# Attention denominators: reciprocal on VectorE in place of Ln and Exp on ScalarE

## The edit

`quotient` leaves ScalarE's program. `divided` on VectorE now waits for the call's last item itself, takes two reciprocals of 64 x 256 from PSUM into `RD`, and then multiplies as before.

```diff
-        def quotient(ci):
-            q.wait_ge(s_ao, CALL_END[ci])
-            q.wait_ge(s_aob, ci)
-            for h in range(2):
-                rows, den = slice(h * 64, h * 64 + 64), slice(64 - h * 64, 128 - h * 64)
-                ins = act(RD[rows, :], PS[4 + ci % 2][den, h * 256:(h + 1) * 256], AF.Ln)
-            ins.then_inc(s_ard, 1)
-            q.wait_ge(s_ard, 2 * ci + 1)
-            act(RD, RD, AF.Exp, scale=-1.0).then_inc(s_ard, 1)
...
         def attention(n0, n1):
...
-                if n - 2 >= n0 and ITEMS[n - 2][3]:
-                    quotient(ITEMS[n - 2][0])
                 if n in NORMS_AT:
                     qk_rs(NORMS_AT[n])
-            quotient(ITEMS[n1 - 1][0])
...
         def divided(ci):
             j, c = CALLS[ci]
-            q.wait_ge(s_ard, 2 * ci + 2)
+            q.wait_ge(s_ao, CALL_END[ci])
+            q.wait_ge(s_aob, ci)
+            for h in range(2):
+                rows, den = slice(h * 64, h * 64 + 64), slice(64 - h * 64, 128 - h * 64)
+                ins = e.reciprocal(out=RD[rows, :], in_=PS[4 + ci % 2][den, h * 256:(h + 1) * 256])
+            ins.then_inc(s_ard, 1)
+            q.wait_ge(s_ard, ci + 1)
```

## The computation

```python
s_all = concatenate([s_loc.reshape(...), s_ctx], axis=-1)   # local window + context keys
p = jax.nn.softmax(s_all, axis=-1).astype(v.dtype)
o = einsum('brqkc..', p_loc, v) + einsum('brqp..', p_ctx, v_ctx)
# beside it: conv -> gates -> linear_scan forward and backward -> h_f + h_b, times gelu
y = concatenate([o, y_b], axis=-1) @ w_out
```

## Where the time went without the edit

| | |
|---|---|
| time, median of 3 runs | 1358.85 us (1357.23 to 1362.21) |
| profiled execution, its own time | 1363.25 us |
| its span (slowest core; all cores 1352.9 to 1361.4) | 1361.4 us |
| TensorE busy | 1222.2 us (90%) |
| VectorE busy | 555.5 us (41%) |
| ScalarE busy | 421.5 us (31%) |
| chain that ended last: TensorE / DMA / VectorE / ScalarE | 79% / 7% / 5% / 4% |

### Its profile

One profiled execution on the slowest core, in us unless ns is written; L12 is line 12 of the kernel. 1 busy time (PEld: TensorE's weight loads), 2 busy tenths in 40 slices (PEclk: granted clock), 3 DMA queues, 4 the chain that ended last, 5 costly groups with the idle time before them and its releaser, 6 DMA issues.

```text
span 1361.4 us, 17426 instructions; the slowest of 8 cores (1352.9 to 1361.4 us)
## 1 busy us (share of the span) xinstructions
PE 1222.2 (90%) x6414; PEld 564.6 (41%) x6414; DVE 555.5 (41%) x843; ACT 421.5 (31%) x602; POOL 106.1 (8%) x162
## 2 busy tenths in 40 slices
PE   0596999999688578999899999999998999999999
PEld 0242444444243234444344444444444544444444
DVE  0232421236865463545343544445454243432111
ACT  2351111136675865521111233111133245111100
POOL 1200000002301010011000000100000000100000
PEclk9997999999798689999999999999998999999999
DMA  9899755606332439359996304999523513995011
GB/s 175 170 162 169 112 94 92 114 1 105 78 65 45 82 68 165 62 81 168 170 172 106 62 1 73 165 168 170 109 44 125 93 23 55 160 172 102 9 62 55
DMA packets 27938, 139.75 MB, mean 103 GB/s; under 512 B 5072, under 2 KB 5328, under 8 KB 15952
## 3 DMA queue, kind: packets, MB, share of 16 engines
q0 software_dynamic: 22096, 121.12, 53.2%
q1 hardware_dynamic: 5760, 17.52, 3.7%
HBM read 251.33 MB, written 8.40 MB: 191 GB/s over the span
## 4 chain that ended last, share of the span: by engine, by line
PE 79%; DMA 7%; DVE 5%; ACT 4%; issue 3%; POOL 1%; DVEq 0%; ACTq 0%; POOLq 0%; SPq 0%
PE pp L371 43%; PE pp L446 22%; DMA RING<-wgu 4%; PE pp L470 4%; DMA RING<-wada 3%; PE pp L713 2%; ACT SCR L775 2%; PE pp L531 1%; PE pp L606 1%; ACT H L775 1%; PE pp L591 1%; DVE WD L1007 1%; ACT WD L775 1%; PE pp L401 1%; PE pp L594 1%
## 5 line engine op out<-in xcount | busy, mean ns | idle before, releaser
L371 PE MATMUL pp<-H,RING 128*128 128x512 bf16 x2944 | 651.1, 383 | 36.6 <-DMA RING<-wgu 20.6
L371 PEld LDWEIGHTS pp<-H,RING 128*128 128x128 bf16 x2944 | 288.4, 99 | 389.5 <-issue 54.5
L775 ACT ACTIVATE SCR<-pp 128x512 f32<-128x512 f32 (+2 forms) x230 | 154.3, 673 | 547.3 <-PE pp L371 486.4
L446 PE MATMUL pp<-HID,WD 128*128 128x512 bf16 x1408 | 306.3, 379 | 0.0
L1007 DVE TENSOR_TENSOR HID<-SCR,pp 128x512 bf16<-128x512 f32 x176 | 120.9, 687 | 358.3 <-PE pp L371 357.6
L446 PEld LDWEIGHTS pp<-HID,WD 128*128 128x128 bf16 x1408 | 137.1, 98 | 164.3
L1010 DVE SCALAR_TENSOR_TENSOR X<-pp,COEF,X 128x512 f32<-128x512 f32 x96 | 72.1, 751 | 220.7 <-PE pp L446 191.2
L775 ACT ACTIVATE SCR<-X 128x512 bf16<-128x512 f32 (+1 forms) x96 | 58.8, 625 | 221.2 <-DVE X L1010 192.8
L1010 DVE SCALAR_TENSOR_TENSOR SCR<-RING,SCF,SCR 128x512 f32<-128x512 bf16 x133 | 99.6, 749 | 8.7 <-DVE SCR L1014 0.5
L1007 DVE TENSOR_TENSOR SCR<-X,SCR 128x512 f32<-128x512 f32 x96 | 62.2, 685 | 31.3 <-ACT SCR L775 31.2
L775 ACT ACTIVATE H<-SCR,MOD,COEF 128x512 bf16<-128x512 f32 x96 | 71.7, 804 | 7.3 <-DVE SCR L1007 7.2
(11 more groups left out here) (95 smaller groups left out, 617.6 us busy)
## 6 DMA issues: line engine op xcount, KB each, us to landing
RING<-wgu POOLq DMA_DIRECT2D x44, 1024.0 KB, 17.7
RING<-wada POOLq DMA_DIRECT2D x36, 1024.0 KB, 12.1
WD<-wdn POOLq DMA_DIRECT2D x44, 512.0 KB, 24.0
RING<-win POOLq DMA_DIRECT2D x5, 1024.0 KB, 9.0
X<-xin SPq DMA_DIRECT2D x2, 2048.0 KB, 13.3
RING<-wout POOLq DMA_DIRECT2D x4, 1024.0 KB, 10.0
yout<-X SPq DMA_DIRECT2D x16, 256.0 KB, 2.0
RING<-btab POOLq DMA_DIRECT2D x4, 896.0 KB, 9.0
```

Of the source, the lines that this page charges most:

```text
L371: ins = e.matmul(out, wv[:, k, cols], H[:, k, tk(t)], start=k == 0, stop=k == 7)
L446: ins = e.matmul(PS[4 + g % 2], WD[:, f, d * 128:(d + 1) * 128], HID[:, f, tk(t)], start=f == 0, stop=f == NF - 1)
L775: return e.activation(out=out, in_=in_, func=func, **kw)
```

## Expected

No engine was taken as full in the attention; what ends last there is often VectorE, in fixed order. 13 us lost against 4 to 8 us won made about 7 us: 1366 us, range 1356 to 1376.

## Measured

Slower: a run takes 2.1% more time than it did.

The changed kernel takes 1385.37 us as the median of 6 runs, the kernel before beside it 1360.72 us; the ratio is 1.0211, with a 95% interval of 1.0165 to 1.0257. It is slower, and by more than forecast. One execution of 1400.77 us counts in this ratio and widens its interval; the other four that count took 1382.59 to 1385.50 us, and their mean is 1.019 of the mean before. Some executions of each kernel fell in a slower state of the chip and lie far above the others; the ratios leave them out, and where three of four executions did (the changed kernel measured again, median 1449.14 us), the fourth stands for it.

A forecast was written before the change was run, and what follows sets the result against it.

The forecast's parts named there:

- The direction: Whole kernel: slower by over 0.5% given 0.50, within 0.5% 0.38, faster by over 0.5% 0.12.
- The relief of ScalarE: Attention: 19 us less ScalarE work over 16 calls, paying only where an exponential is awaited, some 4 to 8 us.
- The price of a reciprocal: VectorE in the attention: 256 elements some 1.5 us, a pair 2.9 us, 46 us over the stage.
- much of it fills waits of VectorE: Attention: much of the 46 us of reciprocals fills VectorE's waits; where there is none, it delays.
- two divisions ahead of the last keys: Late in the attention, without idle time before them: TensorE's wait of 4.9 us for the last keys grows by 5.8.
- two early ones: Two early divisions between scans on VectorE, without idle time before them: 3 to 5 us lost.
- one ahead of the convolution: One early division on VectorE ahead of the last convolution: 2 us lost.
- one at the end: End of the attention: the output projection's wait of 2.7 us grows by 1.7, since 2.9 us replace 1.2.
- The named places: Divisions ahead of the last keys, between early scans, ahead of the last convolution and at the end: 13 us lost together.
- The strongest way the other way: Reciprocals hide in VectorE's waits, a pair nearer 1.2 us: shorter exponential chain wins, 1353 us; faster by over 0.5% 0.12.

## Looking back

### Why the prediction missed the size

The main cause of the loss: the reciprocals put 56.1 us of work on VectorE, the engine whose fixed order the attention waits for, and made it busy in 91% of the two stretches between its first and its last division (one in each half of the attention) instead of 63%. The attention stage grew from 164.6 to 188.4 us, and the rest of the kernel hardly changed. With the same instructions cut to 8 of 256 columns (6.5 us of work in all) the stage took 159.6 us, and the time was 1360.42 us against 1364.53 us before on that chip; so neither the new wait on TensorE nor the move off ScalarE costs anything by itself.

*The direction.* The forecast was a slowdown, since what ends last in the attention is often VectorE. That held. The sum, about 7 us and 1366 us, did not: 23.8 us in the stage, and 1385.37 us.

*The relief of ScalarE*, put at 4 to 8 us where an exponential is awaited, was right. With only 6.5 us of reciprocals left the stage was 5.0 us shorter than before, and TensorE's waits for exponentials were 3.9 us shorter. With ScalarE's logarithms and exponential kept beside the full reciprocals the stage was 6.6 us longer than in the changed kernel, though there the two also ran one behind the other.

*The price of a reciprocal*, put at 1.5 us from one instruction of 8 elements (2.9 us for a pair) and called loose, was 1.75 us. The step took all of the 35 ns between that reciprocal and a multiplication as the price of 8 elements. From 8 to 256 columns the runs give (1754 - 204) / 248 = 6.25 ns for a column, which leaves a start of 154 ns, less than the multiplication's 168 ns at 8 columns: the forecast's 5.4 ns for an element were too low. The Trainium skill, "VectorE: DVE Perf Modes", in the section "Walkthrough: the 8-slice pipeline in each mode", says that the reciprocal is an iterative divide with a repeat count of 8. The traces agree that it is no single pass: 6.25 ns for a column, against about 1 ns for a step with two operands, such as a multiplication (686 ns for 512 columns, 1220 for 1,024). As an estimate, eight periods of the 0.96 GHz that the same page names in its specifications would be 8.3 ns; the measured 6.25 ns decide. Going from 1.50 us (reciprocals cut to 216 columns) to 1.75 us lengthened the stage by 7.7 us, of 16.8 us that were missed.

*The step that failed beside the price* is the one by which "much of it fills waits of VectorE" and only a handful of places lose: two divisions ahead of the last keys, two early ones, one ahead of the convolution, one at the end, 13 us together, and nothing anywhere else. With reciprocals of 1.50 us, 48.1 us in all where the forecast had 46, the stage was 16.1 us longer, not 7. The 2 us above the forecast make perhaps 1.3 of that (an estimate, at the 0.63 us that a further microsecond cost there), so price and accounting share the miss about equally.

The named places were real, and in that kernel their waits grew by 11.7 us together, near the 13. That the sum comes near is luck, for its parts do not: all waits for keys grew by 4.1 us, where 5.8 was forecast for the last keys and 3 to 5 for the early places, and the wait before the output projection grew by 5.4, where 1.7 was. On one core at full length TensorE's wait for the convolution shows its forecast 2 us, before and after:

```profile
PE pp L531 <- DVE SCR L1197: 3.1, 1, 3.1
PE pp L531 <- DVE SCR L1184: 5.3, 1, 5.3
```

What the list put at nothing came to 9.1 us there, and to 16.2 us with the full reciprocals: waits for a PSUM bank that VectorE's division had not yet set free (4.3 and 7.6 us; none before), for GpSimd, which itself waits for VectorE's copies of queries and keys (2.5 and 3.8 us more), and TensorE's products, slower at a lower granted clock (2.3 and 4.8 us more). Each delay in the forecast was taken on a VectorE that is otherwise as idle as before. But as the reciprocals grew from 6.5 to 30.5, 48.1 and 56.1 us, VectorE's idle time between first and last division fell to 29.7, 17.8, 12.6 and 12.3 us, and the price of a further microsecond rose from 0.42 through 0.63 to 0.96 us of the stage. Putting the last keys ahead of a division changed the stage from 188.1 to 188.0 us: the waits for keys fell by 2.7 us and those for banks rose by 2.5 (means of 8 cores). On an engine that full, moving this one step changed nothing; other steps were not moved.

*The strongest way the other way*, hidden reciprocals at about 1.2 us for a pair, needed a reciprocal three times as fast as it is. With 6.5 us of reciprocals in all, a faster outcome does come, by 0.3%. With the 19 us that such pairs make, the stage would be some 165 us, as before (an estimate, from 159.6 us and 0.42 us for each further one), so even then the gain was not in sight.

Open: TensorE's busy time grew by 4.8 of the 23.8 us at the lower granted clock (0.79 against 0.84 in the stage), which comes with its longer waits. How much of these 4.8 us the stage would have lost without the lower clock was not tried.

### What to carry to other kernels

Before work is moved to an engine that is half idle, add the moved work to its busy time over the stretch concerned, and look whether the idle time lies in waits that will stay: here 41.2 us of idle time took about half of 56 us, some 12 us of it stayed idle to the end, and the price of a further microsecond rose from 0.42 to 0.96 us. Ask also which buffers the engine sets free: once it is late, their waits appear where there were none. Take the price of an instruction by its slope over the width, not from the difference of two short ones. Moving two short ScalarE steps (1.2 us for a call) to one long VectorE step (3.5 us) lost here; with the reciprocals cut to 8 columns (0.4 us for a call) it won 0.3%.

### What the runs showed of the hardware

A reciprocal on VectorE from PSUM to SBUF in fp32, over 64 partitions, took 204, 954, 1504 and 1754 ns for 8, 128, 216 and 256 columns: a straight line of 6.25 ns for a column. A reciprocal of 8 columns over 128 partitions, from SBUF, took 203 ns. The same 256 columns over 64 partitions take 379 ns as a logarithm on ScalarE, and the exponential behind a pair of them, over 128 partitions, 417 ns. The Trainium skill, "ScalarE: Activation LUTs", in the section "What it computes", advises VectorE's reciprocal over ScalarE's own reciprocal function, for accuracy; that function is in none of these kernels. A logarithm and an exponential were a third way, and here the cheaper one: 1.2 us of ScalarE for a call against 3.5 us of VectorE.
